# The first triangular inverse of a chunked scan made from both products, and a new order of ScalarE's copies

**Profiler page.** One profiled execution on the slowest core, in us unless ns is written; L12 is line 12 of the kernel. 1 busy time (PEld: TensorE's weight loads), 2 busy tenths in 40 slices (PEclk: granted clock), 3 DMA queues, 4 the chain that ended last, 5 costly groups with the idle time before them and its releaser, 6 DMA issues.

```text
span 1857.1 us, 28664 instructions
## 1 busy us (share of the span) xinstructions
PE 1818.0 (98%) x12190; PEld 1435.3 (77%) x12190; DVE 739.3 (40%) x1599; ACT 475.7 (26%) x1016; POOL 115.6 (6%) x133
## 2 busy tenths in 40 slices
PE   8999999999899999999999999999999999999999
PEld 3344655898887888888878888878888888888888
DVE  1223525666346857574211000048667563110000
ACT  2112235343243124641111000051237321110000
POOL 0000500554100000000000000000000000000000
PEclk9999999999899999999999999999999999999999
DMA  8412310000144433433433334343333334434352
GB/s 315 160 46 68 113 46 1 3 5 4 56 175 136 141 132 136 136 124 107 154 137 136 137 136 159 136 159 134 139 136 136 136 113 158 137 140 154 137 181 91
DMA packets 33215, 225.24 MB, mean 121 GB/s; under 512 B 4672, under 2 KB 6080, under 8 KB 6336
## 3 DMA queue, kind: packets, MB, share of 16 engines
q1 hardware_dynamic: 33088, 223.40, 34.1%
HBM read 222.34 MB, written 1.05 MB: 120 GB/s over the span
## 4 chain that ended last, share of the span: by engine, by line
PE 94%; DVE 2%; ACT 2%; SPq 1%; issue 1%; DMA 0%; DVEq 0%; ACTq 0%
PE PS L451 25%; PE PS L592 12%; PE PS L619 8%; PE PS L630 8%; PE PS L1695 8%; PE PS L611 8%; PE PS L1197 2%; PE PS L1210 2%; PE PS L1634 2%; PE PS L464 1%; PE PS L1786 1%; PE PS L565 1%; PE PS L350 1%; PE PS L1725 1%; SPq L1602 1%
## 5 line engine op out<-in xcount | busy, mean ns | idle before, releaser
L451 PE MATMUL PS<-arena,ring 128*128 128x272 f32 (+1 forms) x2176 | 498.1, 389 | 0.0
L451 PEld LDWEIGHTS PS<-arena,ring 128*128 128x128 f32 x2176 | 411.2, 190 | 77.2 <-issue 1.4
L592 PE MATMUL PS<-arena,ring 128*128 128x272 f32 (+1 forms) x1024 | 229.5, 386 | 2.1 <-DVE arena L1053 2.1
L592 PEld LDWEIGHTS PS<-arena,ring 128*128 128x128 f32 x1024 | 194.2, 190 | 36.0 <-DVE arena L1053 2.9
L845 DVE SCALAR_TENSOR_TENSOR arena<-arena,par 128x272 f32<-128x272 f32 (+1 forms) x480 | 214.8, 488 | 16.4 <-issue 0.9
L611 PE MATMUL PS<-arena,ring 128*128 128x272 f32 (+1 forms) x704 | 163.8, 386 | 0.0
L619 PE MATMUL PS<-arena,ring 128*128 128x272 f32 (+1 forms) x704 | 163.8, 386 | 0.0
L1695 PE MATMUL PS<-arena,ring 128*128 128x512 f32 (+2 forms) x448 | 156.6, 509 | 1.7 <-DVEq L1986 1.7
L630 PE MATMUL PS<-arena,ring 128*128 128x272 f32 (+1 forms) x704 | 157.1, 386 | 1.1 <-issue 1.1
L630 PEld LDWEIGHTS PS<-arena,ring 128*128 128x128 f32 x704 | 133.6, 190 | 24.7 <-issue 1.9
L619 PEld LDWEIGHTS PS<-arena,ring 128*128 128x128 f32 x704 | 133.8, 190 | 22.9
(11 more groups left out here) (322 smaller groups left out, 1769.9 us busy)
## 6 DMA issues: line engine op xcount, KB each, us to landing
ring<-stream_dram SPq DMA_DIRECT2D x207, 1024.0 KB, 4.8
arena<-x_dram SPq DMA_DIRECT2D x1, 2048.0 KB, 11.5
cst<-const_dram SPq DMA_DIRECT2D x1, 1080.0 KB, 6.9
out_dram<-H SPq DMA_DIRECT2D x4, 256.0 KB, 2.2
cst<-const_dram SPq DMA_DIRECT2D x1, 912.0 KB, 17.4
arena<-stream_dram SPq DMA_DIRECT2D x1, 512.0 KB, 6.9
par<-param_dram SPq DMA_DIRECT2D x2, 177.0 KB, 10.9
c<-const_dram SPq DMA_DIRECT2D x1, 128.0 KB, 2.3
```

What stands on the lines that cost most here:

```text
L451: last = mm(PS[:, (m + f) % 4, nw], lslot(l, n, KD, 256)[:, k, P * f:P * f + P], NT[:, k, nw], start=k == 0, stop=k == KD - 1)
L592: last = mm(PS[:, i % 4, NQ], lslot(l, n, KD, 256)[:, k, P * (i % 2):P * (i % 2) + P], src[:, k, NQ], start=k == 0, stop=k == KD - 1)
```

**Starting point.**

- median of three runs: 1858.75 us (1858.63 to 1858.9)
- the profiled execution's own time: 1858.9 us
- its span: 1857.1 us
- TensorE (PE) busy: 1818.0 us, 98%
- VectorE (DVE) busy: 739.3 us, 40%
- ScalarE (ACT) busy: 475.7 us, 26%
- GpSimd (POOL) busy: 115.6 us, 6%
- share of the chain that ended last: PE 94%, DVE 2%, ACT 2%
- mean granted TensorE clock: 0.996 of full speed

**Task.**

```python
def rwkv_scan(state0, r, decay, k, v, a_neg, b, reverse, emit):
    ...
    def step(S, inp):
        r_t, w_t, k_t, v_t, a_t, b_t = inp
        sa = jnp.einsum('bhij,bhj->bhi', S, a_t)
        S = S * w_t[:, :, None, :] + sa[..., None] * b_t[:, :, None, :] + v_t[..., None] * k_t[:, :, None, :]
        y = jnp.einsum('bhij,bhj->bhi', S, r_t) if emit else None
        return S, y

    S, ys = lax.scan(step, state0, xs, reverse=reverse)
    return S, (jnp.moveaxis(ys, 0, 1) if emit else None)
...
    rw_c, ctx_states = rwkv_branch(rwkv_prep(uc_sh, *rw_p), (S0, S0), ...)
    rw_l, _ = rwkv_branch(rwkv_prep(u_sh, *rw_p), ctx_states, ..., True)
...
def reference(...):
    x = first_block(...)
    return second_block(x, ...)
```

**Modification.** The first products are now computed twice, once with each operand as the weights, which gives the triangular matrix and its transpose; the second lands in the upper half of the same PSUM bank. VectorE masks the second one into Z (with the other direction's mask), adds the identity there, and transposes Z into W; before, it masked the first one into W, added the identity and transposed W into Z. `first_turned` and `turned` become one function, and the semaphores are named accordingly. In ScalarE's program the work of direction 0 at levels 1, 2 and 5 (the exponentials, the right side and solved side, the turned keys) now stands ahead of the copy of direction 1's product instead of behind it.

```diff
--- before.py
+++ after.py
@@ -285,7 +285,7 @@
         zeroed = [sem(f"zeroed{i}") for i in range(68)]
         SCAN_COUNTS = dict(
             a_made=NCH, a_kept=NCH, first_masked=NCH, first_ready=NCH, b_made=NCH, b_kept=NCH, t_made=NCH, t_kept=NCH, xl_ready=5 * NCH, z_ready=4 * NCH,
-            p_made=5 * NCH, p_kept=5 * NCH, dz_made=5 * NCH, first_summed=NCH, w_ready=4 * NCH, bk_ready=NCH, v_made=NCH, rh_made=NCH - 1, rh_kept=NCH, yv_made=NCH // 2,
+            p_made=5 * NCH, p_kept=5 * NCH, dz_made=5 * NCH, first_turned=NCH, w_ready=4 * NCH, bk_ready=NCH, v_made=NCH, rh_made=NCH - 1, rh_kept=NCH, yv_made=NCH // 2,
             u_made=NCH, u_kept=NCH, sv_made=NCH - 1, s_made=NCH - 1, s_kept=NCH - 1, sp_ready=NCH - 2, y_made=NCH // 2,
             y_kept=NCH // 2, r_made=NCH // 2, r_kept=NCH // 2, zf_ready=NCH, sums_made=NCH, exps_made=NCH, prepared=NCH)
         SCAN = [dict(zip(SCAN_COUNTS, zeroed[d * len(SCAN_COUNTS):])) for d in range(2)]
@@ -1151,7 +1151,8 @@
                     pe.wait_ge(S["u_kept"], n - 1)
                 for q, h in each:
                     a, b, o = AR[n % 3][halves(h), d, q, 0, :], BKF[halves(h), d, q, c, h, :], halves(h)
-                    last = mm(PS[o, 4 * d + 2, heads(q)], a, b, start=True, stop=True)
+                    mm(PS[o, 4 * d + 2, heads(q)], a, b, start=True, stop=True)
+                    last = mm(PS[o, 4 * d + 2, heads(4 + q)], b, a, start=True, stop=True)
                 last.then_inc(S["a_made"], 1)
 
             def key_products(n):
@@ -1205,7 +1206,7 @@
                 if l > 1:
                     pe.wait_ge(S["w_ready"], 4 * n + l - 1)
                 else:
-                    pe.wait_ge(S["first_summed"], n + 1)
+                    pe.wait_ge(S["first_turned"], n + 1)
                 for q, h in each:
                     last = mm(PS[halves(h), 4 * d, 256 + 32 * q:288 + 32 * q], ZW[halves(h), n % 2, d, 1, q, :],
                               P1[halves(h), d, 32 * q:32 * q + 32], start=True, stop=True)
@@ -1407,16 +1408,18 @@
                 m = n - 1
                 for l in range(1, 6):
                     if n < NCH:
-                        for d in range(2):
-                            keep_product(n, l, d)
+                        keep_product(n, l, 0)
                     if l == 1 and n < NCH - 1:
-                        for d in range(2):
-                            chunk_exps(act, n + 1, d, 4 * d + 2)
+                        chunk_exps(act, n + 1, 0, 2)
                     if l == 2 and m >= 0:
                         keep_right_side(m, 1)
                         keep_solved(m, 0)
                     if l == 5 and n < NCH:
                         keep_turned(n, 0)
+                    if n < NCH:
+                        keep_product(n, l, 1)
+                    if l == 1 and n < NCH - 1:
+                        chunk_exps(act, n + 1, 1, 6)
                     if l == 1 and m >= 0:
                         keep_right_side(m, 0)
                     if l == 2 and m >= 0:
@@ -1473,12 +1476,12 @@
 
                 return q4(bank[:, 0:512 if n >= 4 else 256])[:, :, CH * s:CH * s + CH]
 
-            def turned(n, l, d):
+            def turned(n, d, k):
 
                 S = SCAN[d]
-                dve.wait_ge(S["z_ready"], 4 * n + l)
+                dve.wait_ge(S["z_ready"] if k else S["first_ready"], 4 * n + k if k else n + 1)
                 z, w = (ZW[:, n % 2, d, i].rearrange("p q t -> p (q t)") for i in range(2))
-                v.transpose(w, z).then_inc(S["w_ready"], 1)
+                v.transpose(w, z).then_inc(S["w_ready"] if k else S["first_turned"], 1)
 
             def first_mask(n, d):
 
@@ -1486,21 +1489,14 @@
                 dve.wait_ge(S["a_kept"], n + 1)
                 if n >= 2:
                     dve.wait_ge(S["u_made"], n - 1)
-                tt(ZW[:, n % 2, d, 1], q4(PS[:, 4 * d + 2, 0:256]), over(level_mask(d, 0), 4), ALU.mult
+                tt(ZW[:, n % 2, d, 0], q4(PS[:, 4 * d + 2, 256:512]), over(level_mask(1 - d, 0), 4), ALU.mult
                    ).then_inc(S["first_masked"], 1)
 
             def first_inverse(n, d):
 
-                S, w = SCAN[d], ZW[:, n % 2, d, 1]
+                S, z = SCAN[d], ZW[:, n % 2, d, 0]
                 dve.wait_ge(S["first_masked"], n + 1)
-                tt(w, w, over(eye, 4), ALU.add).then_inc(S["first_summed"], 1)
-
-            def first_turned(n, d):
-
-                S = SCAN[d]
-                dve.wait_ge(S["first_summed"], n + 1)
-                z, w = (ZW[:, n % 2, d, i].rearrange("p q t -> p (q t)") for i in range(2))
-                v.transpose(z, w).then_inc(S["first_ready"], 1)
+                tt(z, z, over(eye, 4), ALU.add).then_inc(S["first_ready"], 1)
 
             def key_products(n, d):
 
@@ -1549,7 +1545,7 @@
             for d in range(2):
                 first_inverse(0, d)
             for d in range(2):
-                first_turned(0, d)
+                turned(0, d, 0)
             for d in range(2):
                 key_products(0, d)
             for n in range(NCH + 1):
@@ -1565,7 +1561,7 @@
                             grown(n, l, d)
                         if l < 5:
                             for d in range(2):
-                                turned(n, l, d)
+                                turned(n, d, l)
                     if l == 1 and 4 <= n < NCH:
                         for d in (1, 0):
                             output_part(n, d)
@@ -1575,7 +1571,7 @@
                     if l in (3, 4) and n < NCH - 1:
                         first_mask(n + 1, l - 3)
                         first_inverse(n + 1, l - 3)
-                        first_turned(n + 1, l - 3)
+                        turned(n + 1, l - 3, 0)
                     if l == 5 and n < NCH - 1:
                         key_products(n + 1, 1)
```

**Estimate beforehand.** The prediction took TensorE, working in program order, to bound the chunked scan. Products 7.8 us, less 2 for gaps, plus 10.5 of waits gave about 16 us more: 1875 us, between 1867 and 1881, with chance 0.92 of slower.

**After the run.** The kernel now needs 0.86% more time.

| | before | after |
|---|---|---|
| median | 1858.69 us (4 executions, 1858.3 to 1858.9) | 1874.57 us (4 executions, 1871.93 to 1877.02) |
| ratio, 95% interval | | 1.0086 [1.0068, 1.0103] |
| profiled execution, its span | 1858.9 us, 1857.1 us | 1876.38 us, 1874.6 us |
| TensorE busy, instructions | 1818.0 us, 12190 | 1832.0 us, 12446 |
| mean granted clock, profiled execution | 0.996 | 0.994 |

The change makes the kernel 15.9 us slower. The page of the kernel after: the span, the busy times, and the groups of the growth (the line that waits for ScalarE's copy).

A forecast was written before the change was run, and what follows sets the result against it.

The forecast's parts named there:

- That TensorE is the bound: In the chunked scan, TensorE works in program order, so added work and operand waits both go straight into the end.
- The doubled products: 7.8 us, less 2 for gaps: First products issued twice: about 0.98 us a chunk, 7.8 us in eight; 2 us off for first chunk and filled gaps.
- ScalarE's order: 10.5 us: Direction 1's growth waits for its product's copy, now behind direction 0's work at levels 1, 2 and 5: 10.5 us.
- The split: Waits by level: 5.2 us at level 1 and 2.1 at level 2 (seven chunks each), 3.2 at level 5 (eight).
- The sum of 16 us: Added products, less gaps, plus ScalarE's order over the scan: 7.8 - 2 + 10.5, about 16 us slower.
- The other side: New waits and products fall into slack, only the earlier first inverse shows: about 1856 us; chances 0.04 faster, 0.04 within 0.2%.

**Why the prediction was right in its time, and where its terms were off.**

The forecast was 1875 us, and 1874.57 us was measured. The main cause of the loss is that TensorE, which takes its work in program order and is the bound of the scan, got both more matmuls (256) and new waits (21): with the doubled first products alone the kernel took 1867.58 us and with ScalarE's new order alone 1870.68 us, against 1863.68 us for the kernel before on the same chip; with the granted clock taken out (each time multiplied by the execution's mean granted clock), that is 7.2 and 7.5 us more, and the whole change 13.4 us.

- **That TensorE is the bound, so that work and waits go straight into the end.** It held. During the wait for ScalarE's copy no later matmul was started, and each half of the change alone made the kernel slower.
- **The doubled products: 7.8 us, less 2 for gaps.** The forecast was 5.8 us, and the measured cost 7.2, or some 6.6: taking the clock out this way strips about 0.6 us too much from the kernel before, whose clock was 0.0021 lower. The price was right: direction 1's products went from 0.49 to 0.98 us in a chunk. Gaps exist too: in one chunk the single products of direction 0 and the gaps around them already took 0.93 us, and the doubled ones 0.95. But gaps beside the first products came to 1.6 us in only three places before, and new ones opened elsewhere: with the products alone, the idle time of TensorE's weight loads that the profile puts down to nothing was 13.4 us against 11.3 before, 2.1 us more, where the forecast lacks 0.8 to 1.4; what makes that idle time was not tried.
- **ScalarE's order: 10.5 us.** As waiting time of TensorE's weight loads this was right: the trace shows 21 waits and 9.9 us in the changed kernel. The split was right as well: 5.2 us forecast at level 1 and 5.0 measured in seven waits. As loss of time it was too large: the order alone cost 7.5 us with the clock taken out. The step that failed is that every microsecond of a new wait, as read from where ScalarE's copy would end, is a microsecond of the end. The matmuls themselves waited for the copy only 7.6 us in the changed kernel and 7.2 with the order alone, less than their weight loads. And the idle time of the weight loads that no releaser explains fell when the waits came in, from 11.3 us before to 8.7 with the order alone and about 6 with the change. Either would make the loss smaller than the waits; how much is due to which is not settled.
- **The sum of 16 us.** Work and waits came to about 13 us, not 16. The rest of the 15.9 us goes with the clock, a term that the forecast did not have. The changed kernel ran at a mean granted clock of 0.9944 where the profiled execution before had 0.996, and in the later executions of before a thousandth of clock was worth 1.56 us: about 2.5 us, by an estimate. The kernel before had the better clock in this comparison by chance, as far as the runs show: its four executions took 1858.3 to 1858.9 us, and in 53 later ones its medians were 1863.7 and 1864.0 us. With both kernels on one chip the mean clocks were level (0.9941 and 0.9935), and the change cost 12.0 us (1875.93 against 1863.98, interval of the ratio 1.0041 to 1.0084). The traces bear the 13 us out: from its first product to its last output the scan took 169.9 us before and 184.8 in the changed kernel; with the half-clock stretches in it taken off at the missing share (5.1 and 8.5 us), the change adds 11.5 us, and 12.6 in a second trace of it. So the time came out as forecast by luck in part: the term for the waits was too large by about what the clock added.
- **The other side: waits and products fall into slack, 1856 us.** It is refuted; no run of the change came below 1871 us.

How the clock comes in: the changed kernel's trace has TensorE at 1.2 GHz from 344 to 351 us of the span, after three idle pieces (0.84, 0.21 and 0.61 us) in the first chunk, the last of them ScalarE's new wait. With the old order put back into the changed kernel's first chunk alone, the same stretch ran at full clock in the one trace taken, the first chunk took 15.90 us from chunk sums to chunk sums instead of 19.26, and the mean clock over ten executions was 0.9966 instead of 0.9941. All four traces of kernels with the new order in the first chunk (two of them of the change itself) have such a stretch, and none of the four with the old order has it. That the new wait brings it is still argued and not shown: in one of those four, of the kernel before with the new order alone, the clock had fallen to half level at about 339 us, within the 2.29 us that TensorE stands idle ahead of the first level, 5 us before the first new wait; and the kernel before has that idle time too. The Trainium skill, page "TensorE: Matmul & The Clock Gate", section "Part 1: The HAM clock gate (the "warmup" mystery)", has this clock gate at one of two levels only, half and full; the rows agree, with 0.50 inside the stretch and 1.00 around it.

What fits all kernels is TensorE's idle time from ahead of the first level to the end of level 1 in the first chunk. The three kernels with 1.05 us of it (doubled products there, old order there) had mean clocks of 0.9961, 0.9966 and 0.9969 over 10 to 12 executions each; the others, with 1.66 us (the change) or 2.29 us and more (the kernel before, and that with the new order in whole or at level 1 alone), had 0.9933 to 0.9944. The change shortens one idle piece and adds another, and its clock was much the same as before. This is a match of means; the idle time was changed with little else only in the kernel with the products doubled in the first chunk alone.

What stays open: the kernel before lost clock in most of its later executions (a mean of 0.994 over 53). Its one trace runs at full clock in the first chunk and at half clock for about 10 us in the last chunk of the scan. Five of the eight traces have that second stretch, of the same length, old kernel and changed ones alike, and three have none; what brings it was not tried. All eight have shorter ones behind the scan, and five have some ahead of it. So the mean clock of an execution does not tell where it was lost. With the products doubled in the first chunk alone, the mean clock rose from 0.9935 to 0.9969; the gain in time itself (4.0 us of the medians, interval of the ratio 0.997 to 1.0012) is not established.

The forecast also ended the scan at about 480 us, where the trace before has it run to 502.9; no term of its sum hangs on that.

**What to carry to other kernels.**

On the engine that bounds a stage, look for the copy that its next instruction needs and at what stands in front of that copy in the other engine's program: an order that looks harmless on an engine that is 26% busy cost 7.5 us here, because an in-order consumer waited 21 times. Making a second product to save a transpose can pay only where the transpose is waited for; here that was once, in the first chunk, where the chunk sums then started 5.23 us after the first product instead of 5.30, and the products were paid eight times. Price a new wait from the rows of the matmuls, not of their weight loads, and ask how much idle time stands near it already: waits of 9.6 us by the weight loads and 7.2 by the matmuls cost about 7.5.

**What the runs showed of the hardware.**

The time of one unaltered program went from 1854.7 to 1876.9 us in 53 executions, with the mean granted clock (0.999 to 0.985), a spread of 22 us, which is more than the 15.9 us of the change. A difference of a few microseconds between two such kernels is read only with the granted clock of each execution beside it. And a wait of 0.61 us, right behind other idle time of 0.84 and 0.21 us, was followed by a half-clock stretch: the chunk was 3.4 us longer than with the wait left out, over five times the wait. In another kernel the clock fell within an idle piece of 2.29 us and stayed at half level for about 17 us, with TensorE busy for most of that time; in the one trace of the kernel before, the clock stayed at 1.00 behind the same idle piece.
